# Expert outputs spread to tokens as two fp32r products with an exact one-hot, in two halves chunks apart

### Which function is being tuned?

```python
def _moe_swiglu(x, w_router, w_gate, w_up, w_down):
    ...
    top_logit, top_idx = lax.top_k(logits, TOP_K)          # 2 of 8 experts
    top_w = jax.nn.softmax(top_logit, axis=-1)
    ...
    def expert_block(args):
        xs, e = args
        return (jax.nn.silu(xs @ w_gate[e]) * (xs @ w_up[e])) @ w_down[e]
    yb = lax.map(expert_block, (xb, block_expert))
    y_rows = yb.reshape(n_rows, d) * row_weight[:, None].astype(x.dtype)
    out = jnp.zeros_like(xf).at[row_token].add(y_rows)
    return out.reshape(bn, s, d)
```

### Which lines change?

The spreading product uses an exact one-hot (`in_slot`) as an fp32r operand, and the expert's outputs as a high and a low fp32r part (`y_hi`, written by ScalarE, and `y_lo`, written by VectorE): two fp32r products for each token tile and column half. The router's weight is applied when VectorE accumulates, from a small tile `item_by`. The two column halves are spread apart: the first behind the first chunk's up panel, the second behind the up panel of chunk 3. Both use banks 4 and 5, and the second waits until the first has been accumulated. VectorE accumulates the halves in chunks 1 and 4, and makes the one-hots in chunk 5 rather than 2.

```diff
-                def scatter(n):
-                    pe.wait_ge(S["spread"], n + 1)
-                    for h in range(2):
-                        pe.wait_ge(S["y_sb"], 2 * n + (h + 1))
-                        for tt in range(TT):
-                            ins = pe.matmul(bank[4 + 2 * h + tt][:], spread[:, tt, :], y_sb[:, h * 512:(h + 1) * 512], start=True, stop=True)
-                        ins.then_inc(S["scatter_mm"], 1)
+                def scatter(n, h):
+                    if h == 0:
+                        pe.wait_ge(S["spread"], n + 1)
+                    pe.wait_ge(S["y_lo"], 2 * n + (h + 1))
+                    pe.wait_ge(S["acc_read"], 2 * n + (h + 1))
+                    for tt in range(TT):
+                        pe.matmul(bank[4 + tt][:], spread[:, tt, :], y_hi[:, h * 512:(h + 1) * 512], start=True, stop=False)
+                        ins = pe.matmul(bank[4 + tt][:], spread[:, tt, :], y_lo[:, h * 512:(h + 1) * 512], start=False, stop=True)
+                    ins.then_inc(S["scatter_mm"], 1)
...
                     wide("up", 0, item)
-                    scatter(item)
+                    scatter(item, 0)
                     for s in range(1, FF_CHUNKS):
                         wide("gate", s, item)
-                        if s == 1:
-                            pe.wait_ge(S["acc_read"], item + 2)
                         turn(s - 1, item)
                         wide("up", s, item)
+                        if s == SECOND_HALF:
+                            scatter(item, 1)
                         if s >= 2:
+                            if s == 2:
+                                pe.wait_ge(S["y_lo"], 2 * item + 2)
                             last(s - 2, item)
...
-                        ins = pe.transpose(bank[1][:, tt * P:(tt + 1) * P], weighted[:, tt, :], ident)
+                        ins = pe.transpose(bank[1][:, tt * P:(tt + 1) * P], in_slot[:, tt, :], ident)
...
-                scatter(n_items)
-                pe.wait_ge(S["acc_read"], n_items + 2)
+                for h in range(2):
+                    scatter(n_items, h)
+                pe.wait_ge(S["acc_read"], 2 * n_items + 3)
...
-                def y_out(n):
-                    act.wait_ge(S["y_half"], n + 1)
-                    act.activation(y_sb[:, 0:512], bank[2][:], ACT.Copy).then_inc(S["y_sb"], 1)
-                    act.wait_ge(S["y_whole"], n + 1)
-                    act.activation(y_sb[:, 512:], bank[3][:], ACT.Copy).then_inc(S["y_sb"], 1)
+                def y_out(n, h):
+                    act.wait_ge(S["y_whole"] if h else S["y_half"], n + 1)
+                    act.activation(y_hi[:, h * 512:(h + 1) * 512], bank[2 + h][:], ACT.Copy).then_inc(S["y_sb"], 1)
...
                     widen("up", 0, item)
-                    y_out(item)
+                    y_out(item, 0)
                     for s in range(FF_CHUNKS):
                         if s + 1 < FF_CHUNKS:
                             widen("gate", s + 1, item)
+                        if s == 0:
+                            y_out(item, 1)
...
-                def accumulate(n):
-                    for h in range(2):
-                        dve.wait_ge(S["scatter_mm"], 2 * n + (h + 1))
-                        for tt in range(TT):
-                            a = acc[:, tt, h * 512:(h + 1) * 512]
-                            ins = tt_(a, a, bank[4 + 2 * h + tt][:], ALU.add)
+                def outputs_lo(n, h):
+                    dve.wait_ge(S["y_sb"], 2 * n + (h + 1))
+                    a = slice(h * 512, (h + 1) * 512)
+                    tt_(y_lo[:, a], bank[2 + h][:], y_hi[:, a].bitcast(F32), ALU.subtract).then_inc(S["y_lo"], 1)
+
+                def accumulate(n, h):
+                    dve.wait_ge(S["scatter_mm"], 2 * n + (h + 1))
+                    for tt in range(TT):
+                        a = acc[:, tt, h * 512:(h + 1) * 512]
+                        ins = stt(a, bank[4 + tt][:], item_by[:, tt, :], a, ALU.mult, ALU.add)
                     ins.then_inc(S["acc_read"], 1)
-                    dve.wait_ge(S["acc_read"], n + 2)
+                    dve.wait_ge(S["acc_read"], 2 * n + (h + 2))
...
                     split_panel("up", 0, item)
+                    outputs_lo(item, 0)
...
                             product(s, item)
                             split_panel("up", s + 1, item)
-                            accumulate(item)
-                        if s == 2:
+                            outputs_lo(item, 1)
+                        if s == 1:
+                            accumulate(item, 0)
+                        elif s == SECOND_HALF + 1:
+                            accumulate(item, 1)
+                        elif s == SECOND_HALF + 2:
                             dve.wait_ge(S["routed_mm"], item + 1)
+                            copy(item_by[:], item_w[:, :, bass.ds(item, 1)])
                             for tt in range(TT):
                                 ts_(one_hot[:, tt, :], count, item_pos[:, tt, bass.ds(item + 1, 1)], None, ALU.is_equal)
-                                ins = ts_(weighted[:, tt, :], count, item_pos[:, tt, bass.ds(item, 1)], item_w[:, tt, bass.ds(item, 1)],
-                                          ALU.is_equal, ALU.mult)
+                                ins = ts_(in_slot[:, tt, :], count, item_pos[:, tt, bass.ds(item, 1)], None, ALU.is_equal)
                             ins.then_inc(S["one_hot"], 1)
...
-                accumulate(n_items)
+                for h in range(2):
+                    outputs_lo(n_items, h)
+                for h in range(2):
+                    accumulate(n_items, h)
```

More of the change, by code:

```diff
@@ L260 @@
 FF_CHUNKS = D_FF // FCH
+SECOND_HALF = 3
 PER_ITEM = 3 * FF_CHUNKS
@@ L354 @@
 counts_mm items_ready one_hot routed_mm xe_hi xe_lo spread split_hi split x_split h_made h_hi mem_std mem_inv mem_x mem_turned mem_xT
-panel_wide e_first panel_split e_prod e_turned e_hT_hi y_half y_whole y_sb scatter_mm acc_read
+panel_wide e_first panel_split e_prod e_turned e_hT_hi y_half y_whole y_sb y_lo scatter_mm acc_read
 rms_ss rms_std rms_x attn_proj attn_read qk_std qk_ready turnq_mm turnq_act
@@ L485, in program @@
         one_hot = sb("one_hot", TT, CAP, stack=moe)
-        weighted = sb("weighted", TT, CAP, stack=moe)
-        spread = sb("spread", TT, P, stack=moe)
+        in_slot = sb("in_slot", TT, CAP, stack=moe)
+        spread = sb("spread", TT, P, stack=moe, dtype=F32R)
+        item_by = sb("item_by", TT, 1, stack=moe)
         xe_hi = sb("xe_hi", KB, CAP, stack=moe, dtype=F32R)
         ring_more, ring_more_lo = twice_named("ring_more", RING, PANEL, stack=moe)
-        y_sb = sb("y_sb", D, stack=moe)
+        y_hi = sb("y_hi", D, stack=moe, dtype=F32R)
         acc = sb("acc", TT, D, stack=moe)
+        y_lo = sb("y_lo", D, stack=moe, dtype=F32R)
         moe.close()
@@ L1191, in moe_pe @@
                 pe.wait_ge(S["spread"], 1)
-                pe.matmul(bank[2][:], spread[:, 0, :], x_tm[:, 0, 0:512], start=True, stop=True).then_inc(S["y_half"], 1)
-                pe.matmul(bank[3][:], spread[:, 0, :], x_tm[:, 0, 0:512], start=True, stop=True).then_inc(S["y_whole"], 1)
+                nothing = spread[:].rearrange("p t k -> p (t k)")
+                for b, sem in ((2, "y_half"), (3, "y_whole")):
+                    for h in range(2):
+                        ins = pe.matmul(bank[b][:, h * T:(h + 1) * T], spread[:, 0, :], nothing, start=True, stop=True)
+                    ins.then_inc(S[sem], 1)
                 with pe.Fori(0, n_items) as item:
@@ L1805, in moe_act @@
                     act.activation(spread[:], bank[1][:, 0:T].rearrange("p (t k) -> p t k", t=TT), ACT.Copy).then_inc(S["spread"], 1)
-                y_out(n_items)
+                for h in range(2):
+                    y_out(n_items, h)
             def squares():
@@ L2477, in tokens_lo @@
                     ins.then_inc(S["xe_lo"], 1)
-                def accumulate(n):
-                    for h in range(2):
-                        dve.wait_ge(S["scatter_mm"], 2 * n + (h + 1))
-                        for tt in range(TT):
-                            a = acc[:, tt, h * 512:(h + 1) * 512]
-                            ins = tt_(a, a, bank[4 + 2 * h + tt][:], ALU.add)
+                def outputs_lo(n, h):
[7 more added lines that the diff above has]
+                        ins = stt(a, bank[4 + tt][:], item_by[:, tt, :], a, ALU.mult, ALU.add)
                     ins.then_inc(S["acc_read"], 1)
-                    dve.wait_ge(S["acc_read"], n + 2)
+                    dve.wait_ge(S["acc_read"], 2 * n + (h + 2))
+                dve.memset(item_by[:], 0.0)
                 for tt in range(TT):
```

### Where does the old version spend its time?

How to read it: one execution, slowest core, us unless ns; L and a number is a source line. 1 busy time by engine, 2 the same in 40 slices (tenths; PEclk the granted TensorE clock), 3 DMA queues, 4 the chain that set the end, 5 groups by cost and what they waited for, 6 DMA issues and landing times.

```text
span 2439.7 us, 42815 instructions
## 1 busy us (share of the span) xinstructions
PE 2339.9 (96%) x17534; PEld 2077.2 (85%) x17534; DVE 1724.8 (71%) x1887; ACT 957.8 (39%) x1165; POOL 6.4 (0%) x14
## 2 busy tenths in 40 slices
PE   8999989979999999999999999999989999999998
PEld 7899679968998689989999999998876899876997
DVE  4785377767764488988889788796555777565876
ACT  4334010024432266766667676675144100232000
POOL 0000000000000000000000000000000000000000
PEclk9999999989999999999999999999989999999999
DMA  5223335532324468989889898895512455321554
GB/s 204 105 105 118 140 142 189 189 121 104 118 103 144 173 265 322 360 314 347 334 322 356 318 346 332 324 356 211 188 70 70 156 189 188 131 78 70 186 183 148
DMA packets 68603, 495.18 MB, mean 203 GB/s; under 512 B 7584, under 2 KB 7712, under 8 KB 9104
## 3 DMA queue, kind: packets, MB, share of 16 engines
q1 hardware_dynamic: 67072, 485.57, 54.0%
q0 software_dynamic: 1424, 8.05, 0.9%
HBM read 492.54 MB, written 1.05 MB: 202 GB/s over the span
## 4 chain that ended last, share of the span: by engine, by line
PE 68%; DVE 5%; ACT 1%; issue 1%; DVEq 0%; ACTq 0%
PE wide L336 27%; PE wide L1076 15%; PE wide L1075 15%; PE wide L1171 1%; PE wide L1181 1%; PE wide L892 1%; PE wide L1373 1%; PE wide L1154 1%; PE wide L1359 1%; DVE ring_more_lo L2461 1%; PE wide L1322 0%; PE wide L1356 0%; DVE ring_hi L2459 0%; PE wide L727 0%; DVE ring_lo L2540 0%
## 5 line engine op out<-in xcount | busy, mean ns | idle before, releaser
L336 PE MATMUL wide<-ring_hi,xe_hi 128*128 128x256 f32 x1088 | 315.4, 290 | 7.1 <-DVE ring_more_lo L2461 7.1
L1076 PE MATMUL wide<-ring_hi,xe_lo 128*128 128x256 f32 x1088 | 305.5, 281 | 0.0
L336 PE MATMUL wide<-ring_hi,hT_hi 128*128 128x512 f32 x664 | 262.7, 396 | 2.5 <-DVE ring_lo L2540 2.5
L1076 PE MATMUL wide<-ring_hi,hT_lo 128*128 128x512 f32 x664 | 262.2, 395 | 0.0
L336 PE MATMUL wide<-xT_hi,ring_hi 128*128 128x256 f32 x864 | 244.5, 283 | 6.1 <-DVE xT_lo L2044 3.8
L2461 DVE TENSOR_TENSOR ring_more_lo<-ring_more,ring_hi 128x2048 fp32r<-128x2048 f32 x96 | 219.2, 2290 | 41.3 <-ACT ring_hi L1762 40.3
L2461 DVE TENSOR_TENSOR ring_lo<-ring,ring_hi 128x2048 fp32r<-128x2048 f32 x96 | 219.9, 2290 | 35.0 <-ACT ring_hi L1762 33.6
L1076 PE MATMUL wide<-xT_hi,ring_lo 128*128 128x256 f32 x864 | 244.1, 282 | 0.0
L1075 PE MATMUL wide<-xT_lo,ring_hi 128*128 128x256 f32 x864 | 243.7, 282 | 0.0
L336 PE MATMUL wide<-mix_xT_hi,mix_hi 128*128 128x256 f32 x768 | 226.8, 295 | 5.2 <-DVE xT_lo L2044 5.2
L1075 PE MATMUL wide<-xT_lo,mix_hi 128*128 128x256 f32 x768 | 218.6, 285 | 0.0
(11 more groups left out here) (459 smaller groups left out, 5034.9 us busy)
## 6 DMA issues: line engine op xcount, KB each, us to landing
ring<-in_weights SPq DMA_DIRECT2D x316, 1024.0 KB, 4.8
ring_more<-in_weights SPq DMA_DIRECT2D x120, 1024.0 KB, 4.8
xT<-in_weights SPq DMA_DIRECT2D x24, 1024.0 KB, 4.8
ln_row<-in_ln_rows POOLq DMA_DIRECT2D x4, 1024.0 KB, 6.4
x_tm<-in_x SPq DMA_DIRECT2D x1, 1024.0 KB, 5.5
qkT<-in_mem POOLq DMA_DIRECT2D x1, 1024.0 KB, 5.2
out<-x_tm SPq DMA_DIRECT2D x1, 1024.0 KB, 4.0
cst<-in_consts SPq DMA_DIRECT2D x1, 1009.5 KB, 11.6
```

Of the source, the lines that this page charges most:

```text
L336: ins = self.pe.matmul(out, lhsT, rhs, start=start, stop=stop)
L1076: return pe.matmul(out, lhsT[1], rhs[0], start=False, stop=stop)
```

### How fast was the old version?

| | before |
|---|---|
| median of three runs | 2441.06 us |
| profiled execution | 2441.54 us |
| its span | 2439.7 us |
| TensorE busy | 2339.9 us (96%) |
| VectorE busy | 1724.8 us (71%) |
| ScalarE busy | 957.8 us (39%) |
| DMA moved | 495.18 MB, 203 GB/s on average |

### What did the forecast say?

The prediction took TensorE to bound the expert layer. Eight spreads in the loop save 12.6 us, less 1.6 us for late splits and 0.5 us for the last chain: 10.5 us, from 2441.06 to 2430.5 us, range 2425 to 2437.

### Did it help?

The edit hardly moved the run time (-0.33%).

| | before | after |
|---|---|---|
| median of eight runs | 2440.64 us | 2432.11 us |
| lowest and highest | 2437.20 to 2445.98 us | 2431.35 to 2437.31 us |
| span of the profiled execution | 2439.7 us | 2430.5 us |

The ratio is 0.9967, with a 95% interval of 0.9954 to 0.998. The change makes the kernel 8.5 us faster, and the interval allows 4.9 to 11.2 us.

What follows compares the result with a forecast made beforehand.

Steps and rivals of the forecast that it cites:

- main mechanism: Expert layer: TensorE, busy 102.60 of 103.00 us, bounds an item, so issuing less there shortens it unless VectorE is made late.
- the main saving: Spreading an item's outputs: eight fp32r products at 1.85 us replace 3.43 us of fp32 passes, 1.58 us less an item.
- the two charges against it: Subtracted from 12.6 us saved in the loop: 1.6 us for VectorE late in first chunks, 0.5 us for the ninth spread.
- the sum: Whole kernel: 12.6 - 1.6 - 0.5 = 10.5 us saved, from 2441.06 to 2430.5 us.
- late splits: First chunks of each item: VectorE's panel splits come late, margins 0.2 to 0.6 us; charged 0.2 us an item, 1.6 us.
- strongest way to the other side: Items' first chunks: added 1.3 us of VectorE work and bank hand-overs delay TensorE 1.6 us; with longer tail, 2442 us.
- chain behind the loop: Ninth spread, exposed behind the loop: second half waits until two banks are read, so the chain ends about 0.5 us later.

### Why was the prediction right, and where it was off?

The prediction was 2430.5 us, 10.5 us less than before. Measured were 2432.11 us and 8.5 us less. Direction and main mechanism held, and so did the size of the main saving. Of the two charges against it one did not come and the other was too small, and two effects were missing from the sum.

**The main cause is the operand type, together with the room for VectorE that the two separate halves make.** Spreading one item's outputs took four fp32 products, which the trace records as eight matmuls, 3.43 us of TensorE's time, and now takes eight fp32r products, 1.87 us. TensorE is what the item waits for, so the item shrank from 103.17 to 101.87 us. With the halves kept apart but spread in fp32, an item took 103.4 us and the kernel 2442.15 us. With fp32r but both halves together, it took 103.35 us and the kernel 2447.87 us. Neither part gives anything alone; both of these times hold some 0.3 us an item from a shift of addresses, told below.

The prediction put the saving at 1.58 us an item from the steps of the two kinds of product; the trace shows 1.56 us. The Trainium skill states for this, in "FP8 and Floating Point Precision", section "TensorE Precision Notes", that a true fp32 product takes four passes through the array. The trace comes near in time: an fp32 product of 512 columns occupies 0.86 us (3.43 us for four), an fp32r product 0.23 us, a ratio of 3.7.

**The late splits did not come.** The prediction charged 0.2 us an item for VectorE being late in the first chunks, from margins of 0.2 to 0.6 us. Once the first item has begun, TensorE's only waits for VectorE inside the loop are the 0.40 us at each item's start, which stood there before too. So this term came out at zero. Its strongest way to the other side, that the added VectorE work would eat the saving, is what happens when the halves stay together: TensorE then waits 1.26 us in each item for the four accumulations, because the first transposes need their banks. The separation removes that wait, and the prediction never named it as something the saving depended on.

**Eight bytes were missed.** The new tile for the weights holds two numbers and stands ahead of the token tile, the second weight ring and the accumulator, which all start 8 bytes later. With the tile inside an older one, and all else as changed, an item took 101.58 us, 0.30 us less, and the step behind a product with the tokens' low part fell from 0.1186 to 0.1172 us, where it had been before the change. Over eight items the shift takes back 2.4 us of the 12.5 us saved. Which of the moved tiles matters wasn't tried.

**The chain behind the loop was undersized.** The prediction had it end 0.5 us later because the second half must wait for the two shared banks. From the last down product to the next stage's first product it went from 5.20 to 5.95 us, 0.75 us. With four banks there it is 4.58 us, so the shared banks cost 1.37 us. The accumulations were taken at their old 0.68 us and measured 0.74 us with the weight applied.

**The clock behind the loop was not foreseen.** TensorE now waits twice for about 1.6 us around the last spread, and is busy for 2.41 us of 5.60 us there; before, the fp32 products filled 3.59 us of 4.97 us. The granted clock fell from full (2.4 GHz) to half (1.2 GHz) during the second wait and stayed there in part of what follows: the next 32 products had a mean clock of 0.71 and took 9.57 us, where they had taken 6.92 us at full clock. That is 2.65 us lost. With the two waits filled by idle products the clock stayed full and they took 6.92 us again. With the chain shortened to 4.58 us, but TensorE still idle 1.58 us at its end, the clock fell all the same, to a mean of 0.81. But the same waits didn't always bring the fall. With both halves together TensorE went through the same 4.58 us, busy for 2.80 us against 2.78 us, and the clock stayed full; with the halves spread in fp32 the waits were 1.59 and 1.57 us, and it stayed full too. Each of these is one profiled execution, so it is open whether filling the waits is what kept the clock up.

**The sum from the traces.** 8 x 1.56 us saved, less 8 x 0.30 us for the addresses, less 0.75 us for the chain, makes 9.3 us; the stage itself shows 9.61 us. The 2.65 us of clock lie behind that stage. Ahead of the loop, in code that the change doesn't touch, the profiled execution won 2.31 us; the granted clock between 500 and 600 us was 0.90 there against 0.83 before. That part is no effect of the new code that any run here shows. That the forecast came within 2 us is in part luck: the 1.6 us charged for late splits, which did not come, and the 2.4 us of addresses, which were missing, nearly cancel, and in this pair of executions so do the clock's gain ahead of the loop and its loss behind it.

The Trainium skill says in "TensorE: Matmul & The Clock Gate", Part 1, that the window in which TensorE's activity is judged is free-running and does not start anew with a kernel, and that this is why the point at which the clock changes varies from run to run. Times and mean clocks do vary between runs of one kernel: the unchanged kernel took 2436.85 us at a mean clock of 0.98 and 2446.54 us at 0.976, and the kernel with filled waits 2424.9 us at 0.983 and 2440.36 us at 0.974. With such a spread, 2.4 us in the items' steps can be read in the trace and not in the median.

What stays open: why seven of ten runs of the kernel with filled waits took more than 2436 us. In its profiled execution the clock was 0.84 between 1850 and 1875 us and 0.87 between 2080 and 2105 us, where the changed kernel had 1.00. A fall near the second place also stands in the kernel with four banks behind the loop, which has no filling products: between 2070 and 2085 us its mean clock was 0.66, against 1.00 in the changed kernel.

### What carries over to other kernels?

A saving on the busiest engine only counts as far as the next engine can follow: before shortening a block of products, find the wait that it was hiding, and move or split the work behind that wait in the same change. A small new tile ahead of large ones moves them all: compare the steps of untouched products before and after, and put the tile elsewhere where they have grown. In a kernel whose clock falls at places that move between runs, judge a change of a few microseconds by the stage in the trace, and the whole time only by many runs.

### What did the runs show of the hardware that was not expected?

- Moving tiles in SBUF by 8 bytes changed the step of fp32r products of 256 columns, behind those that use the tokens' low part, from 0.1172 to 0.1186 us on average at full clock, with no wait shown; an item of 101.58 us became one of 101.87 us.
- The same stretch of TensorE, 4.58 us with 2.8 us of work and a wait of 1.6 us at its end, was followed by a mean granted clock of 0.81 in one kernel and of 1.00 in another.
- With TensorE kept busy behind the loop the clock was full there in the profiled execution, and the kernel was not faster in the median: 2437.9 us against 2432.11 us.
